# Hybrid attention and SSD decoder layer: C's convolution leaves TensorE, scan tiles are prepared two ahead, and the output projection's loads are freed

## The chip, the cores and the metric

The kernel runs on the 8 cores of one Trainium2 chip. Each core takes one of the 8 batch elements and computes the whole layer for its 2048 tokens alone. Nothing is exchanged between cores. The time is the device time of the slowest core, in microseconds.

A core has TensorE (matrix products into 8 PSUM banks of 128x512 fp32), VectorE (DVE), ScalarE (ACT), GpSimd (POOL) and SyncE (SP). Each runs its own list of instructions strictly in order, and an instruction that waits holds up all that stand behind it on its engine. DMAs are issued from SP and from POOL here, and share 16 DMA engines.

## The reference

Per batch element, with x of 2048 x 2048 and one combined projection (attention group: 8 heads of 128; SSD group: 32 heads of 64 in 8 groups, state 128, chunk 128):

```python
proj = x @ w_in    # q, k, v, f_logit, z_att, z_ssd, xbc, dt_raw
att = fox_attention(q, k, v, log_sigmoid(f_logit + b_forget)) * silu(z_att)
xbc = silu(causal_depthwise_conv(xbc, conv_w, conv_b))       # 4 taps, 4096 channels
xs, Bm, Cm = split(xbc, [2048, 3072])
dt = softplus(dt_raw + dt_bias); A = -exp(a_log)
y = ssd_chunked(xs, dt, A, Bm, Cm)     # y_diag + C . prev_state, chunk by chunk
y = y + d_skip[:, None] * xs
y = rmsnorm_per_group(y * silu(z_ssd)) * ssd_norm_w
x = layer_norm(2 ** 0.25 * x + concat[att, y] @ w_out)
```

`ssd_chunked` computes, for each chunk of 128 tokens and each head, a masked quadratic part `(C B^T * decay) (dt x)`, the chunk's end state `B^T (decay dt x)`, and the contribution `C prev` of the state that enters the chunk. The state is carried from one chunk to the next with one decay per head.

## The kernel before, in words

All matmuls take bf16 operands. x is held transposed in SBUF (`xT_bf`, 4 quarters q of 512 tokens x 16 blocks kc of 128 channels). The program has three stages.

1. **Start and attention** (0 to about 712 us in the profile). Projections of q, k, v and z_att are interleaved with the attention sweep as filler. A step of the sweep is: `E_act(i)` (exp of the scores on ScalarE), `S_mm(i+1)`, some filler, `PV_mm(i)`. During the last head pair the filler is the first scan tile, `gen_A(0)`.
2. **Scan** (about 712 to 1570 us). There are 8 groups g x 4 quarters q = 32 tiles Q, and each tile has 4 chunks, so 128 chunks n. `gen_A(Q)` (lines 847 to 937) prepares one tile: `proj(j)` for j = 0, 1 (x), 2 (B) and 3 (C), each 16 matmuls of 512 columns into a bank that DVE (even j) or ACT (odd j) copies to `uT`; `conv_fm(2)` and `conv_fm(3)`, the convolution of B and C as 4 matmuls of 512 columns with diagonal weights `dg` plus one matmul for the bias (`cbst`, `ones_bf`); `conv_tok(0)` and `conv_tok(1)`, the same for x but with tokens on the partitions; and `z_unit(0)`, `z_unit(1)`. Each result passes through `SILU2`: a tanh on ACT into `tt`, and right behind it a scalar_tensor_tensor on DVE (product of `tt + 1` and the bank). The SSD's B also goes through a DMA transpose (`tr_B`).
3. **Output projection** (about 1570 us to the end). `gen_out` (line 1091) takes 16 token tiles t with 4 x 24 matmuls of 512 columns each, then residual, LayerNorm and store.

The order is written by a Python loop over the chunks (lines 1323 to 1368). Chunk n first issues `back_pe(n)` (products of the chunk, with `MT_bf`, `Xdd` and the state `prev_bf`), then `front(n+1)` (product C B^T, its copy `cb_bf` and four decay exps `dec` on ACT), then `back_ew(n)` (carry and output on DVE, `prev_bf` on ACT, gating on POOL), `post_yn(n-5)` (normalisation on DVE), some filler of `gen_A(Q+1)`, `front_mid(n+1)` (`MT_bf` on DVE, `Xdd` and `xd` on POOL), `post_tr(n-6)` (DMA transpose of the normalised output), and more filler. `run_A(upto)` runs the generator until its own cost account reaches `upto`. A tile's account is 26.8 per tile (`A_COST`), a quarter of it per chunk. The yields of `gen_A` are the filling steps: 4 matmuls of 512 columns, or a whole convolution. Once per tile `post_rs` computes 4 reciprocal roots with 12 small DVE instructions.

Two things of memory matter. `MT`, `Xdd`, `dec` and `cb` have two buffers, chosen by n % 2, and the chunk's results all go to bank 1; `yn` and `ysm` have three. The bf16 output weights `w_out_bf` (kb 0 to 15) lie over `xT_bf`, and the tiles of the output projection (`mb`, `xt`, `lng`) lie over the slabs and `uT`. So their loads must wait until the last reader is through. Every `Buf` is a note of who wrote and who read a piece; `load_w` (line 815) notes each weight block as a writer of all 16 blocks of its quarter of x.

In `gen_out` the tile t = 0 takes the blocks kb 12 to 15 last, and tile 1 starts only once chunk 128 of the loop is reached (`while "lnb" not in late`, line 1135).

## Time and profile before

| | us |
|---|---|
| median of 3 timed runs | 1915.85 (1913.93 to 1922.3) |
| the profiled execution: its time / its span | 1911.69 / 1910.2 |
| spans of the 8 cores | 1896.9 to 1910.2 |
| TensorE (PE) busy | 1821.9 (95%) |
| DVE / ACT / POOL busy | 984.6 / 721.7 / 548.3 |
| chain that ended last: share of matmuls | 83% |

The profile is that of the slowest core. PE is the time in which matmuls run. One matmul of 512 columns lasts some 380 ns by itself, but they follow each other in a pipeline: a group "x16" of 3.62 us begins a new one each 0.22 us. "Idle before" is the time that an engine stood just before an instruction, with what it waited for.

### The profile page before, as it was taken

To read this page: it belongs to the slowest core of one execution; us is meant where nothing else is said; L and a number is where in the kernel's file an instruction comes from. 1 tells how busy PE (TensorE), PEld (TensorE's weight loads), DVE (VectorE), ACT (ScalarE), POOL (GpSimd) and SP (SyncE) were. 2 spreads that over 40 slices of the span, in tenths; PEclk is the share of its full clock that TensorE was granted. 3 is DMA by queue.
4 is the path that set the end of the run, shared out by engine and by line. 5 is a ranking of instruction groups with operands and counts; after the bars stand their busy time and mean duration, and the time that the engine had idled before them with its cause. 6 is when DMAs were issued, how large, how long until landed. Compare 5 with 4: busy or idle time off the path is not lost.

```text
span 1910.2 us, 34964 instructions; the slowest of 8 cores (1896.9 to 1910.2 us)
## 1 busy us (share of the span) xinstructions
PE 1821.9 (95%) x11750; PEld 1012.8 (53%) x11750; DVE 984.6 (52%) x2177; ACT 721.7 (38%) x1786; POOL 548.3 (29%) x730
## 2 busy tenths in 40 slices
PE   5999899999999889999999999999999998999996
PEld 2444455455445556566656666566656653444443
DVE  0033222222222446767676677666776766565565
ACT  1123433443443555555555555555555540000000
POOL 3000000001000006556555565656555540000000
PEclk9999899999999999999999999999999998999998
DMA  9919154453901612635436363635465565434331
GB/s 146 147 31 128 17 95 68 61 83 51 117 16 34 122 35 77 116 80 108 100 81 128 76 130 79 110 84 101 105 166 127 139 200 174 165 139 160 127 132 55
DMA packets 165313, 196.32 MB, mean 103 GB/s; under 512 B 96840, under 2 KB 123624, under 8 KB 158320
## 3 DMA queue, kind: packets, MB, share of 16 engines
q1 hardware_dynamic: 145744, 125.88, 24.8%
q0 software_dynamic: 19392, 68.20, 23.1%
q8 instruction: 96, 1.57, 0.4%
...
## 4 chain that ended last, share of the span: by engine, by line
PE 83%; DMA 6%; DVE 4%; issue 3%; ACT 2%; SPq 1%; POOL 1%; DVEq 0%; ACTq 0%; POOLq 0%
PE bank L341 83%; DMA vz_slab<-wpack 2%; DMA attst<-atg 1%; ACT P L353 1%; SPq L111 1%; DMA B_tok_r<-BT_r 1%; DMA ysm_r<-yn_r 1%; DMA w_out_bf<-wob 1%; ACT tt L353 1%; DVE xt L367 0%; DVE t_r L357 0%; DVE MT_r L357 0%; ACT vp L372 0%; DVE atg L367 0%; DVE nrw_r L367 0%
## 5 line engine op out<-in xcount | busy, mean ns | idle before, releaser
L341 PE MATMUL bank<-xT_bf,slab 128*128 128x512 bf16 x2048 | 481.9, 382 | 19.5 <-DMA xT_bf<-xT 19.5
L341 PEld LDWEIGHTS bank<-xT_bf,slab 128*128 128x128 bf16 x2048 | 197.7, 98 | 238.2 <-issue 31.5
L341 PE MATMUL bank<-vz_slab,xT_bf 128*128 128x512 bf16 x1024 | 245.2, 382 | 7.5 <-DVE gz L367 5.8
L341 PE MATMUL bank<-xT_bf,slab_r 128*128 128x512 bf16 x1024 | 233.9, 382 | 0.0
L341 PE MATMUL bank<-w_out_bf,mb 128*128 128x512 bf16 x1024 | 233.4, 381 | 0.0
L353 ACT ACTIVATE dec_r<-abc_r,nb_tok 128x128 bf16<-128x128 f32 x512 | 205.2, 401 | 36.0 <-ACT dec_r L353 0.7
L353 ACT ACTIVATE tt<-bank 128x512 f32<-128x512 f32 (+1 forms) x256 | 138.7, 542 | 151.8 <-PE bank L341 133.8
L357 POOL TENSOR_TENSOR t_r<-t_r,xd_r 128x256 f32<-128x256 f32 x120 | 100.1, 834 | 333.3 <-DVE t_r L357 330.2
L341 PEld LDWEIGHTS bank<-w_out_bf,mb 128*128 128x128 bf16 x1024 | 100.6, 98 | 121.4 <-issue 3.4
L341 PEld LDWEIGHTS bank<-xT_bf,slab_r 128*128 128x128 bf16 x1024 | 99.4, 98 | 115.6 <-issue 7.8
L341 PEld LDWEIGHTS bank<-vz_slab,xT_bf 128*128 128x128 bf16 x1024 | 98.6, 99 | 113.8 <-issue 13.0
L357 POOL TENSOR_TENSOR abc_r<-abc_r,mask 128x512 f32<-128x512 f32 x128 | 150.6, 1177 | 8.3 <-DMA abc_r<-acs_d 7.8
L353 ACT ACTIVATE P<-bank,G_off 128x512 bf16<-128x512 f32 x192 | 125.8, 687 | 57.1 <-PE bank L341 57.0
L341 PE MATMUL bank<-vp,P 128*128 128x129 bf16 x1088 | 115.5, 220 | 31.4 <-ACT P L353 25.5
L341 PEld LDWEIGHTS bank<-vp,P 128*128 128x128 bf16 x1088 | 82.4, 98 | 108.2 <-issue 58.7
L341 PE MATMUL bank<-w_ex_r,mb 128*128 128x512 bf16 x512 | 121.5, 380 | 0.0
L353 ACT ACTIVATE sc_r<-sc_r 128x1 f32<-128x1 f32 x16 | 3.2, 203 | 305.6 <-DVE sc_r L362 305.6
L341 PE MATMUL bank<-slab_r,xT_bf 128*128 128x256 bf16 x1024 | 118.0, 273 | 0.0
L341 PE MATMUL bank<-slab,xT_bf 128*128 128x256 bf16 x1024 | 117.0, 273 | 0.0
L341 PE MATMUL bank<-qT,kT 128*128 128x512 bf16 (+1 forms) x320 | 111.1, 349 | 0.0
L373 DVE CAST kT<-bank 128x512 bf16<-128x512 f32 x32 | 22.1, 691 | 170.4 <-PE bank L341 170.4
L367 DVE SCALAR_TENSOR_TENSOR gz<-tt,bank 128x256 f32<-128x256 f32 x64 | 26.9, 421 | 158.8 <-ACT tt L353 158.3
...
## 6 DMA issues: line engine op xcount, KB each, us to landing
abc_r<-acs_d SPq DMA_DIRECT2D x128, 256.0 KB, 3.5
...
```

The source lines that it names most:

```text
L111: return e.dma_start(out=o, in_=a, **kw)
L341: return p.op("pe", lambda e: e.matmul(outap, lhsT, rhs, start=start, stop=stop), reads, writes, signal)
L353: return e.activation(out=outap, in_=in_, func=func, scale=scale, **kw)
L357: return p.op(eng, lambda e: e.tensor_tensor(out=outap, in0=in0, in1=in1, op=op), reads, writes)
L367: return p.op(eng, lambda e: e.scalar_tensor_tensor(out=outap, in0=in0, scalar=scalar, in1=in1, op0=op0, op1=op1), reads, writes)
L373: return p.op(eng, lambda e: e.tensor_copy(out=outap, in_=in_), reads, writes)
```

## The change

- **Two ahead.** Chunk n now issues `front(n+2)` and `front_mid(n+2)`; two chunks are prepared before the scan begins, in the attention stage. The filler runs 7 account units ahead (`LEAD`), so that a tile's generator ends about one chunk before the tile begins, and its successor starts at once. The chunk's results alternate between bank 1 and bank 4.
- **C's convolution.** `conv_fm(3)` is gone. `conv_C` computes it in fp32 from `uT`: bias and first tap on ACT (Identity), three taps as scalar_tensor_tensor on DVE into `cv`, then tanh on ACT from `cv` and the product on DVE.
- **Products a step behind.** `SILU_L` replaces `SILU2`: the tanh is issued at once, the DVE product one filling step later (`later`, `tick`). In the attention stage nothing is deferred. The units stand in another order: proj 3, 2, 0, B's convolution, proj 1, x's first convolution, z 0, x's second, z 1.
- **Loads.** `load_w` notes only the 4 blocks of x that a weight block overlays. The first loads of the output projection (x tiles 0 and 1, `mb` 1, `lng`) move from the start of `gen_out` into the last `gen_A`, each behind the last reader of its space.
- **LayerNorm of tile 0** (`finish(0)`, with its statistics) is issued after the first evacuation of tile 1; for other tiles its place is the same.

```diff
@@ -746,7 +754,9 @@
-        dg = [RB.alloc([128, 16, 128], BF16, "dg0"), RD1.alloc([128, 16, 128], BF16, "dg1")]
+        dg = [RB.alloc([128, 12, 128], BF16, "dg0"), RD1.alloc([128, 12, 128], BF16, "dg1")]
+        cv = RB.alloc([128, 512], F32, "cv")
+        b_cv = Buf("cv")
...
@@ -815,7 +825,7 @@
-                wr = [b_w[kb]] + (b_xT[kb // 4] if kb < 16 else [])
+                wr = [b_w[kb]] + (b_xT[kb // 4][4 * (kb % 4):4 * (kb % 4) + 4] if kb < 16 else [])
...
+        defq = []
+
+        def later(k, fn):
+            if in_att[0]:
+                fn()
+            else:
+                defq.append([k + 1, fn])
+
+        def tick(flush=False):
+            ready = []
+            for it in list(defq):
+                it[0] -= 1
+                if flush or it[0] <= 0:
+                    defq.remove(it)
+                    ready.append(it[1])
+            for fn in ready:
+                fn()
+            if flush and defq:
+                tick(True)
+
+        def SILU_L(outap, psum_ap, reads, writes, in_view=None, tt_view=None):
+            k = tti[0] % 2
+            tti[0] += 1
+            ACT(ttb[k][:, :], psum_ap, AF.Tanh, reads, [b_tt[k]], scale=0.5)
+            tv = ttb[k][:, :] if tt_view is None else tt_view(ttb[k][:, :])
+            pv = psum_ap if in_view is None else in_view(psum_ap)
...
                    [b_cbst[s], b_const], [bkb[bk]])
-                SILU2(dst[:, :], banks[bk][:, :], [bkb[bk]], [bd])
...
+
+            def conv_C():
+                c0 = g * 5
+                ACT(cv[:, :], uT[:, 3, 0:512], AF.Identity, [b_uT[3], b_cwb], [b_cv], bias=cwb[:, c0 + 4:c0 + 5],
+                    scale=cwb[:, c0:c0 + 1])
+
+                def taps():
+                    for k in range(1, 4):
+                        STT("dve", cv[:, :], uT[:, 3, k:k + 512], cwb[:, c0 + k:c0 + k + 1], cv[:, :], ALU.mult,
+                            ALU.add, [b_uT[3], b_cwb], [b_cv])
+
+                later(1, taps)
+                later(3, lambda: SILU_L(CT[par][:, :], cv[:, :], [b_cv], [b_CT[par]]))
 
...
 
-            yield from proj(2)
             yield from proj(3)
+            for i_, v in enumerate(proj(2)):
+                if i_ == 0:
+                    conv_C()
+                yield v
             if q == 3:
                 pending.append(lambda: load_seq(3 * g + 4))
+            if Q == 31:
+                inherit([b_xt[0]], [b_slab[1]])
+                load_x(0)
+            yield from proj(0)
             yield from conv_fm(2)
-            yield from proj(0)
-            yield from conv_fm(3)
             yield from proj(1)
             if q == 3:
                 pending.append(lambda: load_seq(3 * g + 5))
+            if Q == 31:
+                inherit([b_mb[1]], [b_slab[2]])
+                load_mb(1)
             yield from conv_tok(0)
-            tr_B()
+            later(2, tr_B)
+            zg = z_unit(0)
+            yield from zg
             yield from conv_tok(1)
+            if Q == 31:
+                inherit([b_lng], b_uT + b_dg[0:1] + [b_cv])
+                p.dma("sp", [(lng[:, :], cp("lng"))], "lng", writes=[b_lng])
             yield -1
-            yield from z_unit(0)
             yield from z_unit(1)
             if g == 7:
                 if q < 3:
                     pending.append(lambda: load_w(4 * q, 4 * q + 4))
                 else:
                     load_w(12, 16)
+                    inherit([b_xt[1]], [b_slab[3]])
+                    load_x(1)
 
...
             g, c, par, cq, i2 = idx(n)
...
             for hl in range(4):
-                MM(banks[1][:, hl * 64:(hl + 1) * 64], MT_bf[i2][:, hl * 128:(hl + 1) * 128],
+                MM(banks[yb][:, hl * 64:(hl + 1) * 64], MT_bf[i2][:, hl * 128:(hl + 1) * 128],
...
             g, c, par, cq, i2 = idx(n)
+            yb = 1 + 3 * i2
             hs4 = slice(4 * g, 4 * g + 4)
...
-        state = {"gen": None, "spent": 0.0, "mark": True}
+        state = {"gen": None, "spent": 0.0, "mark": True, "q": 0}
+
+        def start_gen(k):
+            state.update(gen=gen_A(k) if k < 32 else gen_out(), spent=0.0, mark=k >= 32, q=k)
+
+        def run_to(k, upto):
+            while state["q"] < k:
+                run_A(1e9)
+                start_gen(state["q"] + 1)
+            run_A(upto)
 
         def run_A(upto, need_mark=False):
...
                             if kb % 6 == 5 and kb < 23:
                                 yield 1.3
                         evac(n)
+                        if t == 1 and n == 0:
+                            finish(0)
                         yield 1.3
                 if t == 0:
...
                     for k_ in range(4):
                         load_abc(k_)
...
+                    start_gen(0)
             if i % 10 == 0 and i < 240:
                 kb_ = i // 10
...
                 front_mid(0)
+                front(1)
+                front_mid(1)
...
+        A_COST = 25.7
         LAG = 5
+        LEAD = 7.0
         for n in range(128 + LAG + 2):
             Q, cq = n // 4, n % 4
-            if cq == 0 and 0 < n <= 124:
-                run_A(1e9)
-                if Q + 1 < 32:
-                    state.update(gen=gen_A(Q + 1), spent=0.0, mark=False)
-                elif phases >= 3:
-                    state.update(gen=gen_out(), spent=0.0, mark=True)
+            if cq == 0 and n <= 124:
+                run_to(Q + 1, 0.0)
             if n == 128:
...
-            base = state["spent"] if n > 124 else A_COST * cq / 4
+            base = state["spent"] if n > 124 else A_COST * cq / 4 + LEAD
+
+            def fill(part):
+                upto = base + A_COST * part
+                if n < 124 and upto > A_COST:
+                    run_to(Q + 2, upto - A_COST)
+                else:
+                    run_A(upto)
+
             if n < 128:
                 back_pe(n)
-                if n + 1 < 128:
-                    if (n + 1) % 4 == 0:
+                if n + 2 < 128:
+                    if (n + 2) % 4 == 0:
                         run_A(0, need_mark=True)
-                    front(n + 1)
-                load_abc(n + 4)
-                mask_abc(n + 2)
+                    front(n + 2)
+                load_abc(n + 5)
+                mask_abc(n + 3)
                 back_ew(n)
             if LAG <= n < 128 + LAG:
                 post_yn(n - LAG)
-            run_A(base + A_COST / 8)
+            fill(0.125)
             if 0 < n <= 128:
                 post_sq(n - 1)
-            if n + 1 < 128:
-                front_mid(n + 1)
+            if n + 2 < 128:
+                front_mid(n + 2)
             for job in jobs:
                 job()
             if LAG < n < 128 + LAG + 1:
                 post_tr(n - LAG - 1)
```

The first place is TensorE's row of instructions at the start of an even tile in the middle of the scan, first before, then now. `slab` is the weight of a projection, `xs_tok` with `MT` and the lines after it are a chunk's own products.

```order
L341 MATMUL bank<-xT_bf_43,slab_r_102 128x512 x32
L341 MATMUL bank<-xs_tok_r_115,MT_r_154 128x64 x4
L341 MATMUL bank<-Xdd_r_156,B_tok_r_113 128x256
L341 MATMUL bank<-prev_bf_r_164,CT_r_111 128x256
L341 MATMUL bank<-CT_r_111,BT_r_109 128x128
L341 MATMUL bank<-uT_r_104,dg_r_105 128x512 x4
L341 MATMUL bank<-ones_bf_48,cbst_r_107 128x512
L341 MATMUL bank<-xT_bf_43,slab_r_103 128x512 x16
L341 MATMUL bank<-uT_r_104,dg_r_105 128x512 x4
L341 MATMUL bank<-ones_bf_48,cbst_r_107 128x512
```

The same place on TensorE as now ordered:

```order
L347 MATMUL bank<-xT_bf_43,slab_r_103 128x512 x28
L347 MATMUL bank<-xs_tok_r_117,MT_r_155 128x64 x4
L347 MATMUL bank<-Xdd_r_157,B_tok_r_115 128x256
L347 MATMUL bank<-CT_r_113,BT_r_111 128x128
L347 MATMUL bank<-xT_bf_43,slab_r_104 128x512 x16
L347 MATMUL bank<-uT_r_105,dg_r_106 128x512 x4
L347 MATMUL bank<-ones_bf_48,cbst_r_109 128x512
L347 MATMUL bank<-xT_bf_43,slab_r_104 128x512 x12
```

The second group of five convolution matmuls is gone, and B's convolution stands one projection later.

The second place is DVE behind `conv_C`, in a tile of the scan as now ordered: `carry`, `t` and `yn` are the chunk's own work, `cv` the new taps.

```order
L363 TENSOR_TENSOR MT_r_156<-dec_r_154,cb_bf_r_152 128x512
L373 SCALAR_TENSOR_TENSOR cv_r_108<-uT_r_105,cwb_52,cv_r_108 128x512 x3
L379 CAST uT_r_105<-bank 128x512
L363 TENSOR_TENSOR carry_r_165<-carry_r_165,cd_bc_58 128x256
L373 SCALAR_TENSOR_TENSOR carry_r_165<-bank,carry_r_165 128x256
L363 TENSOR_TENSOR t_r_161<-bank,ea_tok_57 128x256
L363 TENSOR_TENSOR t_r_163<-t_r_161,bank 128x256
L373 SCALAR_TENSOR_TENSOR yn_r_139<-uf_r_146,rstd_r_129,normw_r_126 128x256
L373 SCALAR_TENSOR_TENSOR CT_r_113<-tt_18_61,cv_r_108 128x512
```

The three taps stand ahead of the copy of B's projection and of the next chunk's carry, and the product for C follows at the end of that chunk's work.

The third place is TensorE at the end of the scan: the products of chunks 126 and 127 and the output projection around them (`w_out_bf`, `w_ex`), first before.

```order
L341 MATMUL bank<-w_out_bf,mb_165 128x512 x10
L341 MATMUL bank<-xs_tok_r_116,MT_r_153 128x64 x4
L341 MATMUL bank<-Xdd_r_155,B_tok_r_114 128x256
L341 MATMUL bank<-prev_bf_r_164,CT_r_112 128x256
L341 MATMUL bank<-CT_r_112,BT_r_110 128x128
L341 MATMUL bank<-w_out_bf,mb_165 128x512 x2
L341 MATMUL bank<-w_ex_r_142,mb_165 128x512 x8
L341 MATMUL bank<-w_out_bf,mb_165 128x512 x16
L341 MATMUL bank<-xs_tok_r_116,MT_r_154 128x64 x4
L341 MATMUL bank<-prev_bf_r_164,CT_r_112 128x256
L341 MATMUL bank<-w_out_bf,mb_166 128x512 x16
```

And now, from the last matmuls of tile 0 on:

```order
L347 MATMUL bank<-w_out_bf,mb_167 128x512 x7
L347 MATMUL bank<-w_ex_r_144,mb_167 128x512 x8
L347 MATMUL bank<-w_out_bf,mb_167 128x512 x16
L347 MATMUL bank<-xs_tok_r_118,MT_r_155 128x64 x4
L347 MATMUL bank<-Xdd_r_157,B_tok_r_116 128x256
L347 MATMUL bank<-prev_bf_r_166,CT_r_114 128x256
L347 MATMUL bank<-xs_tok_r_118,MT_r_156 128x64 x4
L347 MATMUL bank<-prev_bf_r_166,CT_r_114 128x256
L347 MATMUL bank<-w_out_bf,mb_168 128x512 x16
```

Before, 26 matmuls of tile 0 stood between the products of chunks 126 and 127. Now tile 0 is through before chunk 126, and nothing stands between the two chunks.

## Rows read from the trace of the kernel before

**Rows 1.** The page's first line: span, instructions, and the span of all cores.
```profile
span 1910.2 us, 34964 instructions; the slowest of 8 cores (1896.9 to 1910.2 us)
```

**Rows 2.** Busy by stretch: length, PE, PEld, DVE, ACT, POOL, clock, DMA share, GB/s.
```profile
740.00:1540.00 800.00, 796.73 (x5865) 498.76 (x5864) 564.43 (x1307) 420.13 (x1174) 469.72 (x610) 0.99 0.50 109
...
1580.00:1585.00 5.00, 2.65 (x11) 1.25 (x12) 4.48 (x8) 0.00 (x0) 0.00 (x0) 0.50 0.22 52
```

**Rows 3.** Timeline of TensorE in one tile: start, us, what.
```profile
1035.04 0.28 PE L341 MATMUL bank<-xs_tok_r,MT_r 128*128 128x64 bf16 x4
...
1047.16 1.03 PE L341 MATMUL bank<-uT_r,dg_r 128*128 128x512 bf16 x4
1048.02 0.38 PE L341 MATMUL bank<-ones_bf,cbst_r 128*128 128x512 bf16 x1
...
1061.72 0.28 PE L341 MATMUL bank<-xs_tok_r,MT_r 128*128 128x64 bf16 x4
```

**Rows 4.** What DVE waited for, 740 to 1540 us: total, times, longest.
```profile
DVE xs_tok_r L367 <- ACT tt L353: 53.2, 30, 2.4
DVE gz_tok_r L367 <- ACT cb_bf_r L353: 50.9, 27, 2.1
DVE gz_tok_r L367 <- ACT tt L353: 32.3, 30, 1.4
DVE CT_r L367 <- ACT tt L353: 19.3, 28, 1.1
DVE uT_r L373 <- PE bank L341: 13.3, 20, 1.0
```

**Rows 5.** Groups of DVE instructions: count, busy, mean ns, idle before.
```profile
L357 DVE TENSOR_TENSOR MT_r<-dec_r,cb_bf_r 128x512 bf16<-128x512 bf16 x128 | 87.8, 686 | 1.0 <-ACT dec_r L353 1.0
...
L367 DVE SCALAR_TENSOR_TENSOR xt<-xt,sc_r,lnb 128x512 f32<-128x512 f32 x63 | 48.1, 764 | 11.4 <-DMA lnb<-cpack 4.5 <-DVE xt L367 0.5
...
L367 DVE SCALAR_TENSOR_TENSOR CT_r<-tt,bank 128x512 bf16<-128x512 f32 x32 | 22.0, 687 | 22.6 <-ACT tt L353 22.4
```

**Rows 6.** Timeline of DVE in one tile.
```profile
1039.73 1.21 DVE L357 TENSOR_TENSOR MT_r<-dec_r,cb_bf_r 128x512 bf16<-128x512 bf16 x1
...
1043.88 0.42 DVE L357 TENSOR_TENSOR carry_r<-carry_r,cd_bc 128x256 f32<-128x256 f32 x1
1044.41 0.42 DVE L367 SCALAR_TENSOR_TENSOR carry_r<-bank,carry_r 128x256 f32<-128x256 f32 x1
...
1046.60 0.42 DVE L357 TENSOR_TENSOR MT_r<-dec_r,cb_bf_r 128x512 bf16<-128x512 bf16 x1
```

**Rows 7.** Timeline of TensorE at the scan's end, idle before in brackets.
```profile
1582.35 0.37 PE L341 MATMUL bank<-xs_tok_r,MT_r 128*128 128x64 bf16 x4 [10.39 <-DVE MT_r L357]
...
1582.72 4.73 PE L341 MATMUL bank<-w_out_bf,mb 128*128 128x512 bf16 x16
...
1589.02 3.63 PE L341 MATMUL bank<-w_out_bf,mb 128*128 128x512 bf16 x16
```

**Rows 8.** Timeline of DVE and of SP there.
```profile
1578.41 0.48 DVE L367 SCALAR_TENSOR_TENSOR yn_r<-uf_r,rstd_r,normw_r 128x256 bf16<-128x256 f32 x1 [10.77 <-DMA ysm_r<-yn_r]
...
1550.15 12.51 SPq L111 DMA_DIRECT2D w_out_bf<-wob  x4
```

**Rows 9.** The chain of waits there: start, us, what.
```profile
1565.99 12.31 DMA ysm_r<-yn_r
```

**Rows 10.** Timeline of TensorE from attention into the scan, and at 1414 us.
```profile
706.08 0.33 PE L341 MATMUL bank<-vp,P 128*128 128x129 bf16 x3 [2.10 <-ACT P L353]
...
718.29 0.27 PE L341 MATMUL bank<-Xdd_r,B_tok_r 128*128 128x256 bf16 x1 [1.38 <-POOL Xdd_r L357]
...
1414.78 0.27 PE L341 MATMUL bank<-Xdd_r,B_tok_r 128*128 128x256 bf16 x1 [0.97 <-DMA B_tok_r<-BT_r]
```

**Rows 11.** Timeline of ACT at the last attention steps.
```profile
703.40 0.28 ACT L353 ACTIVATE cb_bf_r<-bank 128x128 bf16<-128x128 f32 x1 [0.21 <-PE bank L341]
703.57 1.88 ACT L353 ACTIVATE dec_r<-abc_r,nb_tok 128x128 bf16<-128x128 f32 x4
```

138 lines of the change are left out of this document (77 added, 61 removed).

## The prediction

> **What bounds the kernel now.** I read the busy time by stretch first. From 740 to 1540 us, in the middle of the scan, TensorE is busy for 796.73 of 800 us [rows 2]. The reader should then check whether it is really at its pace or only covered by long matmuls, so the timeline of TensorE comes next: four convolution matmuls of 512 columns begin at 1047.16 and the next one at 1048.02, so 0.215 us each [rows 3]. The clock in the stretch is 0.99 [rows 2]. There is no hidden idle, so the scan lasts as long as its columns. One tile takes 1061.72 - 1035.04 = 26.7 us [rows 3].
>
> The second engine is DVE, busy for 564 of 800 us [rows 2]. Busy share is not its load, since it also loses time between dependent instructions. So I take what it waits for: the five largest waits are 53.2 + 50.9 + 32.3 + 19.3 + 13.3 = 169 us in 800 [rows 4], that is in 30 tiles, 5.6 us per tile. DVE is therefore occupied for about 26.7 - 5.6 = 21.1 us per tile. ACT and POOL are busy for 420 and 470 of 800 us [rows 2] and stay well below TensorE.
>
> The chain of waits and the timelines at the two ends of the scan come last. At its end TensorE stands for 10.39 us, for MT of the last chunk [rows 7]. DVE had not made it since it was held by a normalisation, 10.77 us, whose buffer a DMA transpose had not yet left [rows 8]. That transpose took 12.31 us [rows 9]; ahead of it on SP four weight loads had held the queue for 12.51 us [rows 8]. At the scan's start there is a wait of 1.38 us, before it one of 2.10 us in attention, and one of 0.97 us at 1414 [rows 10].
>
> **The change part by part.** *C's convolution.* Five matmuls of 512 columns per tile leave TensorE: 5 x 0.215 = 1.08 us [rows 3]. 31 of the 32 tiles are prepared in the scan, where TensorE has no gaps: 31 x 1.08 = **-33.4 us**, if no other engine takes over as the pace. The new tile is 25.6 us.
>
> What comes in its place must fit beside it. ACT gets one more operation of 512 columns, at most the 1.88 us of four exps of 128 columns [rows 11]; it is busy for 420 of 800 us [rows 2], so about 14 of 26.7 us per tile, and this is free. DVE gets three taps, which the trace does not show. Nearest is the LayerNorm's scalar_tensor_tensor of 512 with all tensors in SBUF, 764 ns; from the bank it is 687 ns for C's old product [rows 5]. Each tap reads what the one before wrote; such a pair shows 0.11 us between (1043.88 + 0.42 to 1044.41) [rows 6]. So 3 x 0.87 = 2.6 us, and C's product, now from SBUF, 0.08 more. There is a surcharge: MT, with both inputs in SBUF, took 0.42 us with POOL idle and 1.21 us beside it [rows 6], on average 0.69 [rows 5], so 0.27 over its best. Four instructions per tile of this kind add 4 x 0.27 = 1.1 us on average, 0 at best and 4 x 0.79 = 3.2 at worst. I take the average. DVE then needs 21.1 + 2.7 + 1.1 = 24.9 of 25.6 us, between 23.8 and 27.0. That is 97%, the tightest place of the forecast. I still cost it at nothing. The cover is the distance of two: MT and Xdd now have a whole chunk of 6.4 us to spare, and the banks of the filler come round every four units.
>
> The one tight loop is from chunk to chunk: products, carry on DVE, `prev_bf` on ACT, next products. It is longest where the product for C, two copies or products of the filler, MT and the 12 root instructions lie in one chunk. Between the end of an MT at 1040.9 and the next carry at 1043.9 lie the 12 root instructions: 3 us [rows 6]. From the chunk's products on, DVE has the chunk's own five instructions, near 0.42 us each [rows 6], 2 us, waits for the projection's end (3.9 us in), then copy, MT, B's product and roots, up to about 10 us, and the state is ready near 11.3. It is wanted two chunks after, at 12.8. So 1.5 us of slack remain. If the cover is gone, TensorE pays what DVE exceeds 25.6 us by, 31 times.
>
> At this place the Trainium skill has a rule against the change (SBUF — State Buffer, on the shared port pair): a DVE instruction with two SBUF inputs and a GpSimd one that reads SBUF exclude each other for the whole instruction, and one with a single SBUF input is free of it. The convolution's product read a bank and `tt`; the taps and C's new product read only SBUF, so all four come under the rule. By this rule, MT's 0.42 against 1.21 us is such a wait, and the trace agrees. The sum above already carries it by MT's rows. Without it DVE would need 23.8 us.
>
> *Two ahead.* On TensorE it only moves instructions. It takes away the waits for Xdd at the scan's start and for B's transpose at 1414: 1.4 + 1.0 = **-2.4 us** [rows 10]. By the account of the filler the transpose is now issued some 14 us before its use rather than 9. The load and the mask of `abc` on SP and POOL move one chunk forward with `front`, so two chunks still lie between them, and neither passes another engine's wait. In the attention stage chunk 1 is prepared too: a copy of 0.28 and four exps of 1.88 us [rows 11] stand on ACT ahead of the last attention exps, where TensorE already waits 2.10 us [rows 10]: **+2.2 us**. Between nothing (if POOL and TensorE had slack there) and 4, when the clock follows.
>
> *C's convolution of tile 0* runs in the attention stage without any delay between tanh and taps. ACT waits there for three taps, 2.6 us, and the exps of attention queue behind it, which TensorE needs; 1.1 us of matmuls go. I take **+1.6 us**; the bounds are -1.1 and +3.
>
> *The end of the scan.* The chained load issues go: each load waited for the landing of the one before, since all four noted the same 16 blocks. Now each has its own. And MT of the last chunk is made two chunks before, ahead of the held normalisation. So the 10.39 us go. What is late next: the filler before `gen_out`'s stop is used up before chunk 126, one chunk sooner than before, so chunk 127's products follow 126's at once and wait for the state: last evacuation of tile 0, two carry instructions, `prev_bf`, some 0.7 + 0.9 + 0.5 = 2.1 us. Net -8.3 us. The 10.39 us had also brought the clock down: at 1580 to 1585 it is 0.50, 1.2 GHz [rows 2], and 16 matmuls took 4.73 instead of 3.63 us [rows 7]. A wait of 2 us hardly does so: another -1.1. Together **-9.4 us**, between 0 (the stall moves to another instruction) and -11.5.
>
> *Products a step behind, loads moved, LayerNorm of tile 0*: DVE waits less and TensorE does not wait for DVE in the scan, so nothing. Unchained loads put 2 MB at once before the transposes; their users are two chunks off, 12.8 us.
>
> **Sum**: -33.4 - 2.4 + 2.2 + 1.6 - 9.4 = -41.4 us. The profiled execution took 1911.7 us, of which the span is 1910.2 [rows 1]; so 1870.3 us by its measure. The timed runs have their median 4.2 us above that execution (1915.85), so I forecast **1874 us**.
>
> **The rivals.**
> *DVE becomes the pace, mildly.* For it: 24.9 of 25.6 us, and an engine that waits in order cannot use every gap. Against: the deferral takes out just the waits on tanh that made 5.6 us per tile. With 0.5 us per tile over, it is 31 x 0.5 = +15.5: 1889 us.
> *The stall at the scan's end stays.* For it: 3 MB (four weight blocks and an x tile) are now issued together just before a transpose, and the one of 12.31 us [rows 9] also stood behind large loads. DVE would be held ahead of tile 0's evacuations and the carry. Against: the transpose is wanted only some 9 us after its issue. TensorE would then stand about as before: 1874 + 9.4 = 1883 us.
> *Slower: DVE shut out by POOL.* If the taps, C's product and MT all take their worst, DVE needs 27.0 plus 4 x (1.21 - 0.69) = 2.1, so 29.1 us per tile: 31 x 3.5 = +108, 1982 us. It decides for slower from 27.3 us per tile on, where 31 x 1.7 us eat the gain and half a per cent. For it: a row of 1.21 us [rows 6]. Against: the mean is 0.69 [rows 5], and POOL is busy for only 59% [rows 2].
> *The gain is there only in part.* A wait that I did not see, of C's longer way (ACT, DVE, ACT, DVE) to its first use, once per tile: it has more than 12 us; 1 us per tile would give 1905.
>
> **How the numbers follow.** Forecast 0.67; DVE the pace 0.14; stall stays 0.10; partly 0.05; slower 0.04. The likeliest case has 1866 to 1881 by its own bounds. The range takes in the first two rivals: 1864 to 1896. A measurement of this kernel can tell 0.5% (9.6 us) from nothing. Faster by more than that is everything below 1906: the first three cases and most of the fourth, 0.93; within 0.5%, 0.03; slower, 0.04.
>
> **What would show it.** In the profile after, a tile should last 25.6 us and TensorE stay above 99% busy in the scan; taps near 0.76 us; DVE near 80% busy by its page and waits on tanh down to a fifth; no wait of TensorE for MT over 1 us, one near 2 us for `prev_bf` before the last chunk; SP's weight loads within some 3 us; attention's end 3 to 4 us later than 712. I am wrong if TensorE waits for DVE once per tile (DVE the pace), or stands for more than 5 us near the scan's end.

## The result and the profile after

The changed kernel took 1899.4 us (median; 1898.6 to 1900.15), the kernel before 1914.7 us beside it: a ratio of 0.9923 (95%: 0.9909 to 0.9937). That is 15 us of the 41 forecast, and 3.4 us outside the range. All ratios below are against runs of the kernel before on the same chip. Executions in which half of the chip ran at a lower clock are left out of them; where too few were left, no ratio is given.

The page of the slowest core (core 7) and its stretch in mid-scan; the columns of the last row are those of [rows 2]:

```profile
span 1897.7 us, 35295 instructions; the slowest of 8 cores (1879.5 to 1897.7 us)
...
740.00:1540.00 800.00, 783.40 (x5880) 495.86 (x5878) 709.05 (x1409) 447.08 (x1227) 522.92 (x621) 1.00 0.55 112
```

TensorE is no longer full: 783.40 of 800 us against 796.73 [rows 2]. DVE went from 564 to 709 us. The timeline of TensorE gives the length of the tiles; each row is the first matmul of a tile (tiles 0, 1, 4, 5, 6, 7, 8 and 31):

```profile
725.17 0.28 PE L347 MATMUL bank<-xs_tok_r,MT_r 128*128 128x64 bf16 x4
...
755.67 0.28 PE L347 MATMUL bank<-xs_tok_r,MT_r 128*128 128x64 bf16 x4
...
835.78 0.28 PE L347 MATMUL bank<-xs_tok_r,MT_r 128*128 128x64 bf16 x4
...
861.33 0.28 PE L347 MATMUL bank<-xs_tok_r,MT_r 128*128 128x64 bf16 x4
...
887.01 0.28 PE L347 MATMUL bank<-xs_tok_r,MT_r 128*128 128x64 bf16 x4
...
914.02 0.28 PE L347 MATMUL bank<-xs_tok_r,MT_r 128*128 128x64 bf16 x4
...
941.88 0.28 PE L347 MATMUL bank<-xs_tok_r,MT_r 128*128 128x64 bf16 x4
...
1552.55 0.31 PE L347 MATMUL bank<-xs_tok_r,MT_r 128*128 128x64 bf16 x4
```

The four tiles of this group (tiles 4 to 7) last 25.6, 25.7, 27.0 and 27.9 us. The first two are the forecast, the other two are 1.4 and 2.3 us over it. The pattern comes back in every group: the first tile takes 25.5 or 25.6 us, the second 25.7 to 26.4, the third 26.4 to 27.6 and the fourth 27.7 to 28.2. From tile 1 to tile 31 the mean is (1552.55 - 755.67) / 30 = 26.56 us. The same two rows of the kernel before (core 1):

```profile
737.64 0.28 PE L341 MATMUL bank<-xs_tok_r,MT_r 128*128 128x64 bf16 x4
...
1549.90 0.28 PE L341 MATMUL bank<-xs_tok_r,MT_r 128*128 128x64 bf16 x4
```

Its mean was 812.26 / 30 = 27.08 us, not the 26.7 of the one tile in [rows 3]. On its other cores the mean was 26.95 to 27.13 us.

The groups of DVE's instructions in 740 to 1540 us, columns as in [rows 5]:

```profile
L363 DVE TENSOR_TENSOR MT_r<-dec_r,cb_bf_r 128x512 bf16<-128x512 bf16 x120 | 103.3, 861 | 0.2 <-ACT dec_r L359 0.2
L373 DVE SCALAR_TENSOR_TENSOR cv_r<-uT_r,cwb,cv_r 128x512 f32<-128x512 bf16 x90 | 92.1, 1023 | 9.2 <-ACT cv_r L359 2.6 <-DVE cv_r L373 0.5
L363 DVE TENSOR_TENSOR carry_r<-carry_r,cd_bc 128x256 f32<-128x256 f32 x106 | 80.2, 757 | 0.0
L373 DVE SCALAR_TENSOR_TENSOR yn_r<-uf_r,rstd_r,normw_r 128x256 bf16<-128x256 f32 x117 | 71.9, 615 | 0.1
...
L373 DVE SCALAR_TENSOR_TENSOR xs_tok_r<-tt,bank 128x512 bf16<-128x512 f32 x60 | 41.1, 684 | 20.7 <-ACT tt L359 11.4 <-ACT cb_bf_r L359 8.2 <-ACT junk_r L359 0.7
...
L373 DVE SCALAR_TENSOR_TENSOR CT_r<-tt,cv_r 128x512 bf16<-128x512 f32 x30 | 35.0, 1168 | 0.0
L368 DVE TENSOR_SCALAR ss_r<-ss_r 128x4 f32<-128x4 f32 x30 | 26.9, 897 | 0.0
```

Two of these groups as they were in the kernel before (core 1, the same stretch):

```profile
L357 DVE TENSOR_TENSOR carry_r<-carry_r,cd_bc 128x256 f32<-128x256 f32 x104 | 62.4, 600 | 0.2 <-issue 0.2
L367 DVE SCALAR_TENSOR_TENSOR yn_r<-uf_r,rstd_r,normw_r 128x256 bf16<-128x256 f32 x117 | 56.0, 479 | 0.0
```

The products with both inputs in SBUF are longer: MT 861 ns (686 in [rows 5]), the carry's product 757 (600), yn 615 (479), C's product 1168 (687), and the taps 1023. The first of the root instructions (`ss_r`, 4 columns) takes 897 ns, where it had 498. A product that reads a bank is as before (684). The waits of DVE, TensorE and ACT in the same stretch (total, times, longest):

```profile
DVE xs_tok_r L373 <- ACT tt L359: 11.4, 29, 2.2
...
PE bank L347 <- DVE uT_r L379: 7.5, 7, 1.2
...
ACT prev_bf_r L378 <- DVE carry_r L373: 122.1, 68, 4.1
ACT tt L359 <- DVE cv_r L373: 108.6, 30, 5.0
```

DVE's largest wait was 53.2 us [rows 4] and is 11.4: it hardly waits, and TensorE and ACT now wait for it. ACT's wait for the carry was 20.8 us in the kernel before. In the third and fourth tile of a group DVE has become the pace.

The attention stage. Its last quarter begins for DVE with the clearing of `cbst`; before (core 1), and after (core 7) with what TensorE, ACT and DVE show behind it:

```profile
631.21 0.48 DVE L1270 MEMSET cbst_r<- 128x512 bf16 x1 [0.24 <-PE bank L341]
```

```profile
633.24 0.48 DVE L1355 MEMSET cbst_r<- 128x512 bf16 x1 [0.24 <-PE bank L347]
...
647.06 1.72 DVE L373 SCALAR_TENSOR_TENSOR atg<-acc,rv,gz 128x128 bf16<-128x128 f32 x4 [7.14 <-DMA attst<-atg]
...
648.89 0.58 ACT L378 CAST uT_r<-bank 128x512 bf16<-128x512 f32 x1 [3.97 <-DVE uT_r L889]
...
650.21 0.59 PE L347 MATMUL bank<-vp,P 128*128 128x129 bf16 x4 [4.05 <-ACT P L359]
...
652.34 2.46 DVE L373 SCALAR_TENSOR_TENSOR cv_r<-uT_r,cwb,cv_r 128x512 f32<-128x512 bf16 x3
...
654.89 0.63 ACT L359 ACTIVATE tt<-cv_r 128x512 f32<-128x512 f32 x1 [3.55 <-DVE cv_r L373]
...
656.14 0.48 PE L347 MATMUL bank<-vp,P 128*128 128x129 bf16 x3 [1.91 <-ACT P L359]
...
717.72 0.48 PE L347 MATMUL bank<-vp,P 128*128 128x129 bf16 x3 [3.65 <-ACT P L359]
```

TensorE on core 1 of the same run, at the place where core 7 has its wait of 1.91 us, and the stretch of core 7 behind its wait of 4.05 us (columns as in [rows 2]):

```profile
641.07 0.33 PE L347 MATMUL bank<-vp,P 128*128 128x129 bf16 x3 [3.69 <-ACT P L359]
```

```profile
650.00:660.00 10.00, 7.57 (x33) 3.93 (x33) 5.12 (x10) 3.79 (x9) 0.00 (x0) 0.53 1.03 208
```

From the clearing of `cbst` to the scan's first chunk it took 725.17 - 633.24 = 91.9 us on core 7. On the other cores of this run it was 86.8 to 88.8, and on the 8 cores before 81.1 to 82.8 (81.2 on core 1). Two waits come on the other cores too: ACT stands some 3.5 us for the taps with the exps behind it, so that TensorE stands 3.69 us (core 1; 1.91 us at a lower clock on core 7), and the wait at the end is 3.65 us instead of 2.10 [rows 10].

Core 7 has a third one, which is not the taps': it ends at 650.21, before the taps begin at 652.34. A DMA transpose of attention's output held DVE for 7.14 us; behind that stood the clearing of `uT`; ACT's copy of C's projection, now the first of the tile, waited 3.97 us for the clearing; and the exps stood behind the copy. TensorE had nothing for 4.05 us, and the clock was 0.53 for the next 10 us, near the level of 1.2 GHz. In the kernel before DVE waited for such a transpose too (3.94 us at this place on core 1), and TensorE shows no wait in the 8 us behind it.

The core that ended attention last was the slowest. It was not alone: core 0 reached the scan 6.7 us sooner and ended only 1.0 us sooner (1896.7), since one of its tiles took 36.1 us, with two waits of TensorE for weights (2.20 and 3.47 us) and a clock of 0.83 from 1030 to 1050 us. The kernel before has no wait for weights in its scan on any core.

The scan's end on TensorE and on SP:

```profile
1569.58 0.27 PE L347 MATMUL bank<-prev_bf_r,CT_r 128*128 128x256 bf16 x1 [2.02 <-ACT prev_bf_r L378]
...
1518.60 1.84 SPq L111 DMA_DIRECT2D w_out_bf<-wob  x4
```

The stall of 10.39 us [rows 7] is gone, with a wait of 2.02 us in its place, and four weight loads hold SP for 1.84 instead of 12.51 us [rows 8].

Between the slowest cores of the two kernels (core 7, and core 1 before) the account is: start of the scan +12.8 (712.38 to 725.17), tile 0 +5.2, the 30 tiles -15.4, from tile 31 to the end (1910.2 - 1549.90 before, 1897.7 - 1552.55 after) -15.1: -12.5 us.

### The profile page after: what moved, and what is told of

It is laid out like the page before. It is cut to its first block, busy times and chain, and to the rows that moved or that the text cites. A ratio compares the mean times of both kernels' runs of the same rounds, so it can differ in the third digit from the quotient of the medians.

```text
span 1897.7 us, 35295 instructions; the slowest of 8 cores (1879.5 to 1897.7 us)
## 1 busy us (share of the span) xinstructions
PE 1797.5 (95%) x11590; PEld 998.2 (53%) x11590; DVE 1128.1 (59%) x2273; ACT 741.6 (39%) x1818; POOL 595.6 (31%) x730
## 3 DMA queue, kind: packets, MB, share of 16 engines
q1 hardware_dynamic: 145888, 125.91, 26.1%
## 4 chain that ended last, share of the span: by engine, by line
PE 71%; DVE 11%; DMA 8%; issue 5%; ACT 3%; POOL 1%; SPq 1%; DVEq 0%; ACTq 0%; POOLq 0%
PE bank L347 70%; DMA attst<-atg 3%; DMA vz_slab<-wpack 2%; DVE carry_r L363 2%; DMA slab<-wpack 2%; DVE cv_r L373 1%; DVE MT_r L363 1%; ACT tt L359 1%; ACT P L359 1%; DVE nrw_r L373 1%; DVE yn_r L373 1%; DVE t_r L363 1%; SPq L111 1%; DVE ss_r L368 1%; DVE carry_r L373 1%
## 5 line engine op out<-in xcount | busy, mean ns | idle before, releaser
L363 POOL TENSOR_TENSOR abc_r<-abc_r,mask 128x512 f32<-128x512 f32 x128 | 159.8, 1249 | 9.0 <-DMA abc_r<-acs_d 8.4
L347 PEld LDWEIGHTS bank<-vp,P 128*128 128x128 bf16 x1088 | 83.5, 99 | 113.5 <-issue 63.8
L359 ACT ACTIVATE tt<-bank 128x512 f32<-128x512 f32 (+1 forms) x224 | 119.1, 532 | 42.1 <-PE bank L347 24.6
L363 POOL TENSOR_TENSOR Xdd_r<-xs_tok_r,dtde 128x256 bf16<-128x256 bf16 x128 | 98.7, 771 | 53.5 <-DVE xs_tok_r L373 53.5
```

The costliest lines, as they stand in the source:

```text
L347: return p.op("pe", lambda e: e.matmul(outap, lhsT, rhs, start=start, stop=stop), reads, writes, signal)
L359: return e.activation(out=outap, in_=in_, func=func, scale=scale, **kw)
L363: return p.op(eng, lambda e: e.tensor_tensor(out=outap, in0=in0, in1=in1, op=op), reads, writes)
```

## The experiments

**No taps** (e1).

```diff
-                    for k in range(1, 4):
+                    for k in range(1, 1):
```

> The changed kernel with the three taps of C's convolution left out on VectorE (ScalarE's first product alone goes into silu, so C is computed from one tap). Theory, VectorE is the pace: in the changed kernel it is busy for 709 of 800 us in the scan, three taps of 1.02 us are 3.1 of its 23.3 to 25.4 us per tile, and tiles of 27.0 and 27.9 us stand beside tiles of 25.6. Without the taps every tile should last 25.6 to 25.7 us, the scan from its first chunk to the output stage 820 to 825 us instead of 845 to 853, and the attention stage 3 us less: 1865 to 1872 us instead of 1899. Rival, the slow tiles wait for the loads of weights that POOL issues there, or for traffic: they stay at 27 and 28 us, only the attention stage's 3 us go: 1896.

Measured: 0.9792 (0.9777 to 0.9808), 25 us less than the changed kernel's ratio means. On core 0 tiles 4 to 29 last 25.5 to 25.7 us. The tiles are as the theory has them, and the gain is somewhat less than its 27 to 34 us. The trace shows why: on the slowest core TensorE waited for weights, 9.4 us of it for those of z (total, times, longest):

```profile
PE bank L347 <- DMA slab_r<-wpack: 11.7, 4, 9.4
```

**No weight loads in the scan** (e2).

```diff
-            if g > 7:
+            if k > 3:
                 return
```

> The changed kernel without the weight loads of the groups behind the first four (20 loads of 1 MB that POOL issues in the scan; the later groups are computed from the first groups' weights). Theory, VectorE is the pace and POOL's arithmetic lengthens its instructions: the loads add little; the tiles of 27.0 and 27.9 us lose less than 0.5 us each, 1892 to 1899 us. Rival, the loads make the slow tiles (they fall into chunks 10 to 14 of a group, where tiles are slow, and are 0.88 of the DMA engines' time there): all tiles come to 25.7 us, VectorE's taps of a group's third and fourth tile to those of its first, 1870 to 1876 us.

Measured: 0.9842 (0.9825 to 0.9860), 15.5 us less: far more than the theory allowed, though tiles of 26.5 and 26.2 us stay above 25.7, where the rival wanted none. DVE and POOL on core 5 of the changed kernel:

```profile
889.45 1.94 DVE L363 TENSOR_TENSOR carry_r<-carry_r,cd_bc 128x256 f32<-128x256 f32 x1
...
889.31 0.59 POOL L111 DMA_DIRECT2D slab_r<-wpack  x1
889.93 1.17 POOL L363 TENSOR_TENSOR abc_r<-abc_r,mask 128x512 f32<-128x512 f32 x1
```

The same place without the loads:

```profile
886.91 1.32 DVE L363 TENSOR_TENSOR carry_r<-carry_r,cd_bc 128x256 f32<-128x256 f32 x1
...
886.80 1.16 POOL L363 TENSOR_TENSOR abc_r<-abc_r,mask 128x512 f32<-128x512 f32 x1
```

The carry's product took 0.42 us in [rows 6]. Here it ends 0.3 us after POOL's mask in both kernels, and with the issue of a load in front of the mask it is 0.62 us longer, about the issue's own 0.59 us.

**No skip term on POOL** (e3).

```diff
-            TT("pool", v4(xd[i2][:, :]), ...
+            if c == 0:
+              TT("pool", v4(xd[i2][:, :]), ...
...
-                TT("pool", t2[i2][:, :], t2[i2][:, :], xd[i2][:, :], ALU.add, ...
```

> The changed kernel without the skip term D*x on POOL (two of POOL's five instructions per chunk, 0.79 and 0.86 us, left out except in a group's first chunk; so the output lacks that term). VectorE's own instructions stay as they are. Theory, POOL's instructions hold VectorE's two-SBUF-input instructions off: with 6.6 of 17.6 us per tile of POOL gone, taps come from 1.02 to about 0.92 us, MT from 0.86 to 0.75, the slow tiles from 27.0 and 27.9 to 26.2 or less, 1880 to 1888 us. Rival, VectorE's instructions got longer from something else (memory traffic, their own order): taps stay at 1.02 us, 1896 to 1899 us.

Measured: 0.9870 (0.9852 to 0.9888), 10 us less. DVE's groups on core 5:

```profile
L373 DVE SCALAR_TENSOR_TENSOR cv_r<-uT_r,cwb,cv_r 128x512 f32<-128x512 bf16 x90 | 92.6, 1029 | 15.8 <-ACT cv_r L359 9.1 <-DVE cv_r L373 0.5
L373 DVE SCALAR_TENSOR_TENSOR yn_r<-uf_r,rstd_r,normw_r 128x256 bf16<-128x256 f32 x119 | 58.5, 492 | 0.1
L363 DVE TENSOR_TENSOR carry_r<-carry_r,cd_bc 128x256 f32<-128x256 f32 x108 | 56.5, 523 | 0.0
```

The time is the theory's, the lengths only in part. Carry and yn are back at 523 and 492 ns, but MT (855) and the taps (1029) did not move: they meet the instructions of POOL that are left. What counts is what POOL runs at that moment, and not its share of time alone.

The tiles say more than the time. On core 7, the only one without a wait for weights, tiles 1 to 31 have a mean of 25.69 us, and its span is 1855.0 us. So with less on POOL the excess of the third and fourth tile is gone although the taps are as long as before. What holds the slowest core at 1885.5 us are TensorE's waits for weights, 18.7 us in 740 to 1540 us on core 5, with three tiles of 32 to 33 us.

**C's convolution back on TensorE** (e4), the rest of the change kept.

```diff
-            for i_, v in enumerate(proj(2)):
-                if i_ == 0:
-                    conv_C()
-                yield v
+            yield from proj(2)
...
             yield from conv_fm(2)
+            yield from conv_fm(3)
```

> The changed kernel with C's convolution back on TensorE, both the weights' loads and the tiles as before; two chunks ahead, deferred products, freed loads stay. Theory, only the convolution's move went wrong: a tile lasts 26.7 us, the waits at the scan's start and the 10.4 us at its end are gone, attention ends 2 to 3 us later: against the kernel before -8 to -10 us, 1904 to 1907 us. Rival, the other parts too lose time in the scan (VectorE held by the new order): 1912 us or more. Second rival, the whole gain of 15 us is the end of the scan and the convolution brought nothing: 1899 us.

The edit also sets `A_COST` back to 26.8 and moves two small buffers, which the diagonal weights need. Measured: 0.9911 (0.9896 to 0.9927), level with the change. The theory's number was wrong: the other parts are worth 17 us and not 8 to 10. The second rival was right in that the convolution's move brought nothing (1899 us is 0.992 of the kernel before), and wrong in that all of the gain lies at the scan's end. Tiles 1 and 31 on core 3, mid-scan, and groups of DVE's instructions there:

```profile
746.62 0.28 PE L347 MATMUL bank<-xs_tok_r,MT_r 128*128 128x64 bf16 x4
...
1548.06 0.28 PE L347 MATMUL bank<-xs_tok_r,MT_r 128*128 128x64 bf16 x4
```

```profile
740.00:1540.00 800.00, 800.00 (x5983) 506.64 (x5982) 563.95 (x1318) 432.39 (x1193) 471.95 (x620) 1.00 0.49 113
```

```profile
L363 DVE TENSOR_TENSOR MT_r<-dec_r,cb_bf_r 128x512 bf16<-128x512 bf16 x119 | 100.3, 843 | 0.2 <-ACT dec_r L359 0.2
L373 DVE SCALAR_TENSOR_TENSOR yn_r<-uf_r,rstd_r,normw_r 128x256 bf16<-128x256 f32 x117 | 72.0, 615 | 0.0
L363 DVE TENSOR_TENSOR carry_r<-carry_r,cd_bc 128x256 f32<-128x256 f32 x106 | 55.1, 520 | 0.0
L368 DVE TENSOR_SCALAR ss_r<-ss_r 128x4 f32<-128x4 f32 x30 | 6.7, 225 | 0.0
```

The mean tile is 801.44 / 30 = 26.71 us: two chunks ahead and products a step behind took 0.37 us per tile off core 1 of the kernel before, 11 us, where the forecast had nothing (0.24 us against its fastest cores, 26.95). Moving the convolution then took another 26.71 - 26.56 = 0.15 us per tile, 4.6 us, and attention gave it back: its last quarter is 83.5 to 89.5 us here and 86.8 to 91.9 in the changed kernel.

The groups show which lengths belong to what. MT and yn are longer without any tap, 843 and 615 ns, so this comes with the new order; the carry's product (520) and `ss_r` (225) are shorter than before, and DVE's busy time in the stretch is what it was, 563.95 us against 564.43. With the convolution on DVE the carry's product goes to 757 ns and `ss_r` to 897.

From here on the kernels have plain DMA copies of the same tiles in place of the 192 DMA transposes, so what is computed from B and in the output projection is not the reference's. The first is their base, and the kernel before was changed in the same way.

**Base, and the kernel before, with copies.**

```diff
-                      writes=[b_Btok[par]], transpose=True)
+                      writes=[b_Btok[par]])
```

> The changed kernel with its 192 DMA transposes (B, the normalised y, attention's output) made plain DMA copies of the same tiles, so that B and what goes into the output projection are not transposed. It is the base for the three kernels beside it, which are changed in the same way. If the transposes are nothing that the scan waits for, the time is that of the changed kernel, 0.992 of the kernel before, within 0.004. If their cost shows in VectorE's waits or in the weights' loads (14.6 us to landing), it is lower, to 0.985.

> The kernel before with its 192 DMA transposes made plain DMA copies of the same tiles (B and what goes into the output projection are not transposed). The changed kernel won 11 us from the same edit (0.9863 against 0.9923). Theory, this is the load on the DMA engines, which the transposes lengthen in the stages that both kernels share: the kernel before wins as much, 0.994, or more, since its scan's end waits 12.3 us for a transpose: 0.989 to 0.994. Rival, the transposes hurt the changed kernel only: 0.997 to 1.000.

Measured: base 0.9863 (0.9828 to 0.9897), kernel before 0.9962 (0.9947 to 0.9977): about 11 and 7 us less, so the change is worth 0.990 with copies and 0.992 with transposes. The base lies in its second range. For the kernel before, both ranges were missed, with a gain between them. The base's tiles are those of the changed kernel (25.6, 25.7, 27.0 and 27.9 us on core 5). What goes is drift ahead of the scan: the cores reach attention's last quarter at 621.2 to 625.6 us instead of 621.6 to 633.2, and none takes longer than 88.7 us for it, where core 7 had taken 91.9. The four edits that follow have no measured time with the transposes kept.

**One load a tile later.**

```diff
-            if q == 0 and g > 0:
+            if q == 1 and g > 0:
                 pending.append(lambda: load_seq(3 * g + 3))
```

> The changed kernel, with plain DMA copies in place of the DMA transposes, and with one of the three weight loads per group (the B and C columns of the group after next) issued by POOL one tile later, so that it does not stand within 5 us of the z columns that TensorE needs next. Without all loads the changed kernel won 15 us. Theory, the bunching of the three loads costs these (1 MB takes 14.6 us to land in the changed kernel, 9.4 and 8.7 before): loads land in 9 to 10 us again, no wait for a load is left in the scan, the fourth tile of a group comes from 27.9 to about 27 us; 7 to 13 us less than the base. Rival, the loads cost by lengthening VectorE's instructions wherever they lie: the slow tiles stay as slow or move on by one, within 2 us of the base.

Measured: 0.9861 (0.9833 to 0.9888), the base's. Loads land in 10.6 instead of 13.3 us (core 5), but the slow tiles are 27.0 and 27.7 us: the rival was right.

**Projection copies on ACT.**

```diff
-                CPY("dve" if j % 2 == 0 else "act", uT[:, j, 3:515], ...
+                CPY("act", uT[:, j, 3:515], ...
```

> The changed kernel, with plain DMA copies in place of the DMA transposes, and with the two copies of a tile's projections that VectorE makes (0.68 us each, from the bank) put on ScalarE, which is busy for 447 of 800 us. Theory, VectorE is the pace in a group's last two tiles: 1.36 us per tile come off it, the tiles of 27.0 and 27.9 us come down by about 1 each, TensorE's waits for uT (8.0 us) go: 12 to 19 us less than the base. Rival, ScalarE holds its queue in order and waits for the taps anyway (109 us in 800): the copies stand behind these waits, TensorE waits for them, and the time is the base's or more.

Measured: 0.9820 (0.9793 to 0.9847), 8 us less. The direction is the theory's, the size two thirds of it: on core 5 the third and fourth tile come to about 26.5 and 27.0 us. The mean tile, 26.54 to 26.61 us on the base's cores, falls to 26.15 to 26.29, so the scan wins more than the 8 us, and attention's last quarter loses some of it: 87.9 to 92.1 us against 86.8 to 88.7.

**Attention as before** (g3).

```diff
         def later(k, fn):
-            if in_att[0]:
-                fn()
-            else:
-                defq.append([k + 1, fn])
+            defq.append([k + 1, fn])
...
-                front(1)
-                front_mid(1)
```

> The changed kernel, with plain DMA copies in place of the DMA transposes, and with its two additions to the attention stage taken back: tile 0's products are deferred there as in the scan (so ScalarE's tanh of C waits behind other work and not ahead of the exps), and chunk 1 is prepared at the scan's start. Theory: TensorE's waits of 3.7 us behind the taps and of 3.65 instead of 2.1 us at the stage's end go, with the half clock after each: from the start of the stage's last quarter to the scan's first chunk 82 to 84 us instead of 87 to 92, the scan unchanged or 1 us longer: 4 to 8 us less than the base. Rival, the later end is drift between the cores (they reach that quarter between 622 and 633 us): within 1 us of the base.

Measured: 0.9836 (0.9814 to 0.9858), 5 us less. The last quarter took 79.8 to 80.5 us on all cores, against 86.8 to 88.7 in the base. The theory's time holds. Of the gain in that quarter the rest of the kernel gives back up to 5 us on some cores and nothing on others. Which of the two edits brings the gain, this run does not tell. Without the taps (e1) the quarter took 82.3 to 83.9 us on seven cores, so they are most of it.

**The three together.** The edits are those above.

> The changed kernel, with plain DMA copies in place of the DMA transposes, and three edits together: the two projection copies on ScalarE (alone 8 us), the attention stage's additions taken back (alone 5.4 us), the load one tile later (alone nothing). Theory, the first two are separate and add: 13.4 us less than the base without them, the ratio to the kernel before 0.979, a tile 26.2 us on the average. Rival, with both copies on ScalarE the products deferred in attention stand behind more work and one gain is lost: 0.982 or more.

Measured: 0.9793 (0.9771 to 0.9815), as expected. It is the fastest whose arithmetic is whole but for the copies, and it beats the kernel before with the same copies by 1.7%.

**The same with C's convolution on TensorE**, and DVE's copies kept.

> The changed kernel, with plain DMA copies in place of the DMA transposes, C's convolution back on TensorE, products deferred in attention too, chunk 1 prepared at the scan's start, the load one tile later. With the transposes in place the convolution on TensorE alone was level with the changed kernel (0.9911 against 0.9923). Theory, a tile is 26.7 us whatever VectorE does, attention's last quarter 80 to 82 us: 0.983 to 0.985. Rival, attention's gain of 7 us came from the taps alone, and without them the edit brings nothing: 0.986 to 0.988.

Measured: no ratio; two comparable runs of 1885.4 us, beside 1911.0 of the kernel before. That is 0.987, where 0.9911 less the 0.004 of the copies leaves 0.987 as well: the rival's time. That the taps alone are attention's gain is not shown by it, since the last quarter is shorter here too, 80.7 to 85.4 us against 83.5 to 89.5 with the convolution on TensorE and transposes. With the convolution on TensorE the scan took the same on every core, 849.2 us from its first chunk to output tile 1.

**Taps with one SBUF input.**

```diff
-                        STT("dve", cv[:, :], uT[:, 3, k:k + 512], cwb[...], cv[:, :], ALU.mult, ALU.add, ...
+                        TS("dve", cv[:, :], uT[:, 3, k:k + 512], cwb[...], None, ALU.mult, None, ...
```

> The changed kernel, with plain DMA copies in place of the DMA transposes, and each tap as a tensor_scalar (input times weight, from one SBUF tensor into the same tile): the sum over the taps is left out, the number and size of instructions stay. Theory, an instruction of VectorE with two SBUF inputs waits for POOL's and one with a single SBUF input does not: the three taps take the same time in the scan as in the attention stage where POOL rests, within 5%, while C's product, MT, yn and the carry stay at their lengths, and the time falls by what the taps lose: from 1.02 to 0.6 us or less is 1.2 us per tile, in two tiles of four: 1867 to 1877 us by the kernel before of 1912. Rival, any access to SBUF is held: taps in the scan are 25% or more longer than in attention.

Measured: 0.9784 (0.9766 to 0.9803), 1870.7 us. The time is as expected, the reason is not. The taps in attention and in the scan, on core 5:

```profile
637.39 1.66 DVE L368 TENSOR_SCALAR cv_r<-uT_r,cwb 128x512 f32<-128x512 bf16 x3
```

```profile
L368 DVE TENSOR_SCALAR cv_r<-uT_r,cwb 128x512 f32<-128x512 bf16 x87 | 67.5, 776 | 8.2 <-ACT cv_r L359 1.7 <-DVE cv_r L368 0.5
```

Three take 1.66 us where POOL rests, 0.55 each, and 0.776 each in the scan, 40% more. That is the rival's case: this instruction, with one SBUF tensor, is held too. It loses 0.22 us, and the tap with two inputs 0.20 (2.46 / 3 = 0.82 in attention, 1.023 in the scan), so the 15 us against the base come from the shorter instruction and not from a wait that is gone. C's product (1167 ns), MT and yn keep their lengths, and the carry's product is 684 instead of 763. The Trainium skill (SBUF — State Buffer, the shared port pair) counts `tensor_scalar` among those that can enter a mode with two ports; if it does so here, the rule fits. No run here shows whether it does.

**Two issues per load, and small loads.**

```diff
+            if k > 3:
+                parts = [(slabs[k % 4][:, a:a + 8, :], src[:, a:a + 8, :]) for a in (0, 8)]
```

> The changed kernel, with plain DMA copies in place of the DMA transposes, and each of the 20 weight loads in the scan issued by POOL as two of half the size: the same bytes, twice the issue instructions (0.59 us each). Theory, the loads cost by their issue instructions: each lengthens an unbroken run of POOL's, which VectorE's two-input instruction waits out (a carry product of 1.94 us beside an issue, 1.32 us without): 20 more issues x 0.6 us, 8 to 14 us more than the base of 0.986: 0.990 to 0.994. Rival, they cost by their traffic: nothing changes, within 2 us of the base.

```diff
-            p.dma("pool", [(slabs[k % 4][:, :, :], src)], ...
+            n16 = 16 if k < 4 else 1
+            p.dma("pool", [(slabs[k % 4][:, 0:n16, :], src[:, 0:n16, :])], ...
```

> The changed kernel, with plain DMA copies in place of the DMA transposes, and each of the 20 weight loads in the scan cut to a sixteenth of its bytes (the rest of a tile keeps the first groups' weights, so the later groups are not computed from their own), issued by POOL as before. Theory, the issue instruction is what costs VectorE: the fourth tile of a group stays near 27.8 us, and only TensorE's waits for a load (9 us in 800 on one core of the base) go: at most 5 us less than the base, 0.983 to 0.986. Rival, the traffic costs: all of the 15 us that the loads were worth come back, 0.978 or less.

Small loads: one comparable run, 1888.7 us beside 1916.4 of the kernel before, no ratio; its trace decides. Tiles 4, 7 and 8 on core 5, and the DMA issues (count, KB each, us to landing):

```profile
823.78 0.28 PE L347 MATMUL bank<-xs_tok_r,MT_r 128*128 128x64 bf16 x4
...
902.03 0.28 PE L347 MATMUL bank<-xs_tok_r,MT_r 128*128 128x64 bf16 x4
...
929.89 0.28 PE L347 MATMUL bank<-xs_tok_r,MT_r 128*128 128x64 bf16 x4
```

```profile
slab<-wpack POOLq DMA_DIRECT2D x10, 64.0 KB, 2.5
```

With a sixteenth of the bytes, landed in 2.5 us, the fourth tile still takes 27.9 us, and the first three 78.3 as in the changed kernel. On all cores the mean tile is 26.54 to 26.58 us, the base's, where it is 26.06 to 26.08 without the loads. So the 15 us of the loads are not their traffic. What is left is what a load takes on POOL, its issue. Two issues per load: 0.9881 (0.9851 to 0.9911), 3 us above the base with intervals that overlap, where 8 to 14 were expected. The 3 us are also taken on another chip than the base. On the four cores with hardly a wait for weights (0, 3, 4 and 7) the mean tile is 26.44 us, no longer than the base's 26.54 to 26.61, and the third tile is even shorter (26.1, 25.9 and 26.7 in the first groups on core 0, where the base has 26.6, 27.0 and 26.4). What was lost were waits for the weights, 16 us on core 1. So an issue does not cost 0.6 us wherever it stands, and the sum of the theory fell. That it costs only where it lies in front of a POOL instruction for which DVE is held fits the rows of the carry's product above; no run here moves an issue by itself to show it.

## Why the prediction was wrong, step by step

- *C's convolution off TensorE, -33.4 us, "cost at nothing" on DVE.* **This step failed.** The columns did go (tiles of 25.6 us exist), but DVE needed more than a tile. The term that was mis-sized is the 3.8 us per tile for the move (2.7 for the new work and 1.1 for the surcharge), which left the old instructions at their lengths. The 21.1 us of the old work held for the new order alone: in e4 the same sum is 26.7 - (87.1 + 31.0 + 28.3 + 18.5 + 11.4) / 30 = 20.8 us. From e4 to the changed kernel DVE's groups gain 5.2 us per tile: the taps 3 x 1.023 = 3.1 (put at 3.4), C's product 0.5 (put at 0.35), and old instructions 1.6 (put at nothing), of which the carry's product is 0.8, `ss_r` 0.7 and MT 0.1. So DVE needs 20.8 + 5.2 = 26.0 us. The changed kernel's own rows give 26.6 - (11.4 + 8.2 + 2.6 + 1.4 + 0.7) / 30 = 25.8. Both are over the 25.6 us of TensorE, and the forecast had 24.9. With the taps left out and C's product still from SBUF (e1, core 0), the carry's product is at 600 ns again and `ss_r` at 684, so a part of the 1.6 us is the taps' doing.
- *The surcharge read from one pair of rows.* "0.42 us with POOL idle" was a reading too far: POOL's add ended at 1046.66, during this MT, and its next instruction began at 1046.81. The row of 1.21 us did end 0.3 us after POOL's mask.
- *The average over tiles.* A mean need of 26.0 us would have cost 0.4 us per tile; 1.0 was lost, since the excess is not spread evenly: 0.0, 0.1, 1.4 and 2.3 us in the four tiles of a group. POOL's loads take part in the last two (without them 0.9 and 0.6), and the first two, where TensorE is the limit, cannot give back what these lose. I had seen surcharges between 0 and 0.79 us in [rows 6] and took the mean; where the long ones fall I did not ask.
- *The chunk's loop with 1.5 us of slack* was the right place to look: ACT waits 122 us for the carry (20.8 before, 40.9 in e4) and 109 for the taps, and TensorE's own waits behind it are short and many. TensorE's rows of waits come to 16 us in 800 (7.5 for `uT`, 4.2 for `prev_bf`, 2.9 for the carry, 1.4 for weights), while 30 x (26.56 - 25.6) = 29 us were lost. The rest lies in what the profile counts as busy.
- *Two ahead, products a step behind: -2.4 and nothing.* Too small: 0.37 us per tile or 11 us against the slowest core before, with the convolution on TensorE (e4). "No hidden idle" was wrong. The busy time of 796.73 us and one tile of 26.7 hid a mean of 27.08.
- *Attention, +2.2 and +1.6.* Right in kind, too small: +4 to +8 us on seven cores and +10.7 on core 7. The wait at the end went from 2.10 to 3.65 us (+1.6, put at +2.2). The taps were the dearer part: with them left out (e1) the quarter is 82.3 to 83.9 us on seven cores, so they are worth 4 to 5 us, where 2.6 was put. ACT stood some 3.5 us for them and TensorE 3.7, with a lower clock behind it, which I had allowed only at the other place. What made core 7 the slowest was not in the forecast: the new order of the projections puts ACT's copy behind a clearing on DVE, and DVE stood there for a transpose. g3, on copies in place of the transposes, brings the quarter to 79.8 to 80.5 us.
- *Waits for weights* had no term. Seven of the eight cores of the changed kernel have them in the scan, and none had before; on core 0 one tile took 36.1 us with them.
- *The scan's end, -9.4.* Right: MT's stall is gone, 2.02 us for `prev_bf` stand there as forecast (2.1), SP is free in 1.84 us. Tile 0 and the end together brought -9.9 us (+5.2 and -15.1): the filler runs further ahead, which the first tile pays and the last chunks get back. In e4, without the convolution's move, tile 0 is 4.8 us longer than before too.
- *The rivals.* The first one happened, at twice its size (1.0 instead of 0.5 us per tile), together with a longer attention stage. The path there was another than the rival's, an uneven one: two tiles of four at TensorE's pace and two over it. The rival of DVE shut out by POOL at 29.1 us per tile did not.
